# First layer's opening put in another order (loads, norms, evictions), with S5's chunk step in three operations in place of five

**Profiler page.** The page is one execution under the profiler, slowest core; times in us unless marked ns, Lnnn a source line. Parts: engine busy times, 40 slices in busy tenths (PEclk is TensorE's granted clock), DMA queues, the critical chain, the costliest instruction groups (busy, mean ns, idle before and its releaser), DMA issues.

```text
span 2170.9 us, 38301 instructions; the slowest of 8 cores (2161.8 to 2170.9 us)
## 1 busy us (share of the span) xinstructions
PE 1944.1 (90%) x13512; PEld 1068.9 (49%) x13512; DVE 1268.2 (58%) x2914; ACT 922.2 (42%) x1847; POOL 156.1 (7%) x203
## 2 busy tenths in 40 slices
PE   1257979997999999999998997997999999999997
PEld 0134435553555555555554643554455555555553
DVE  5674788883356357575554388888155524333347
ACT  3761554444437442525146474444444731211113
POOL 1012000100000011011001000000100000000000
PEclk9988989998999999999999998999999999999998
DMA  9876311111652237676437223110354232222214
GB/s 189 194 136 106 60 26 21 33 33 55 145 131 45 40 62 133 111 130 126 74 115 195 52 40 57 25 32 18 97 117 114 40 54 34 33 38 40 40 20 157
DMA packets 156460, 171.87 MB, mean 79 GB/s; under 512 B 7728, under 2 KB 151216, under 8 KB 156144
## 3 DMA queue, kind: packets, MB, share of 16 engines
q0 software_dynamic: 91728, 99.40, 28.9%
q1 hardware_dynamic: 31104, 50.71, 7.4%
q10 hardware_dynamic: 33440, 19.31, 3.4%
HBM read 225.32 MB, written 32.96 MB: 119 GB/s over the span
## 4 chain that ended last, share of the span: by engine, by line
PE 70%; DVE 16%; DMA 6%; issue 4%; ACT 2%; ACTq 0%; DVEq 0%; POOL 0%; POOLq 0%
PE ps L354 53%; DVE sb_arena L1250 12%; PE ps L355 8%; DMA sb_wts<-w_ada 3%; PE ps L580 3%; DMA sb_wts<-w_in 2%; PE ps L587 2%; PE ps L479 2%; PE ps L376 1%; DVE sb_aux L1250 1%; DVE sb_arena L816 1%; PE ps L512 1%; ACT sb_aux L664 1%; PE ps L365 1%; DVE sb_bA L816 0%
## 5 line engine op out<-in xcount | busy, mean ns | idle before, releaser
L354 PE MATMUL ps<-sb_hb,sb_wts 128*128 128x416 bf16 (+2 forms) x4480 | 908.2, 343 | 62.2 <-DMA sb_wts<-w_in 34.3
L354 PEld LDWEIGHTS ps<-sb_hb,sb_wts 128*128 128x128 bf16 x4480 | 432.7, 99 | 415.2 <-issue 87.0
L1312 DVE SCALAR_TENSOR_TENSOR sb_x<-ps,sb_mod,sb_x 128x416 f32<-128x416 f32 (+1 forms) x400 | 248.2, 641 | 169.8 <-PE ps L355 168.9
L354 PE MATMUL ps<-sb_bB,sb_wts 128*128 128x416 bf16 (+1 forms) x1680 | 334.8, 339 | 6.1 <-DVE sb_bB L1250 5.7
L354 PE MATMUL ps<-sb_bA,sb_wts 128*128 128x416 bf16 (+1 forms) x1680 | 332.3, 338 | 1.3 <-ACT sb_bA L1149 1.3
L1035 ACT ACTIVATE sb_tb<-ps 128x416 bf16<-128x416 f32 (+1 forms) x320 | 157.2, 514 | 340.4 <-PE ps L355 320.9
L354 PEld LDWEIGHTS ps<-sb_bB,sb_wts 128*128 128x128 bf16 x1680 | 164.8, 98 | 136.9 <-issue 9.8
L354 PEld LDWEIGHTS ps<-sb_bA,sb_wts 128*128 128x128 bf16 x1680 | 164.0, 98 | 129.6 <-issue 1.5
L355 PE MATMUL ps<-sb_hb,sb_wts 128*128 128x416 bf16 (+3 forms) x640 | 218.5, 341 | 0.0
L1250 DVE TENSOR_TENSOR sb_arena<-sb_arena,sb_s5c 128x512 f32<-128x512 f32 (+1 forms) x276 | 169.3, 645 | 14.7 <-DVE sb_bB L1250 0.5
L1000 ACT ACTIVATE sb_hb<-sb_x 128x416 bf16<-128x416 f32 (+1 forms) x200 | 94.5, 535 | 183.7 <-DVE sb_x L1312 137.8
(11 more groups left out here) (146 smaller groups left out, 1738.9 us busy)
## 6 DMA issues: line engine op xcount, KB each, us to landing
sb_wts<-w_ff POOLq DMA_DIRECT2D x64, 512.0 KB, 8.0
sb_wts<-w_ada POOLq DMA_DIRECT2D x48, 512.0 KB, 8.4
sb_wts<-w_in POOLq DMA_DIRECT2D x40, 512.0 KB, 8.2
sb_x<-xT SPq DMA_DIRECT2D x8, 1664.0 KB, 21.0
sb_wts<-tctab POOLq DMA_DIRECT2D x16, 640.0 KB, 4.3
xs<-sb_x SPq DMA_DIRECT2D x4, 1664.0 KB, 6.1
sb_x<-xs SPq DMA_DIRECT2D x4, 1664.0 KB, 19.4
yT<-sb_x SPq DMA_DIRECT2D x4, 1664.0 KB, 6.2
```

Of the source, the lines that this page charges most:

```text
L354: h.matmul(bank[:, 0:tn], lhsT=wts[:, s, k, 128 * mm:128 * mm + 128], rhs=bufk(src, k, t0, tn), start=(k == 0), stop=False)
L1312: done(h.scalar_tensor_tensor(out=x[:, m, 0:hc], in0=p[:, 0:hc], scalar=mod[:, gate + m, 0:1], in1=x[:, m, 0:hc], op0=ALU.mult, op1=ALU.ad ...
```

**Timings so far.**

| | before |
|---|---|
| time, median of 3 | 2180.89 us (2180.17 to 2181.43) |
| profiled execution, its own time | 2172.47 us |
| its span, slowest core | 2170.9 us (cores 2161.8 to 2170.9) |
| busy PE / DVE / ACT | 90% / 58% / 42% |
| TensorE busy in 50 to 100, 100 to 150, 150 to 200, 200 to 250 us | 13.6, 32.8, 30.7, 40.7 us of 50 |
| VectorE busy in the same | 32.8, 37.0, 27.3, 28.4 us |
| granted clock in the same | 1.00, 0.90, 0.73, 0.93 |
| PE busy in 300 to 350 and 500 to 550 us | 35.1 and 36.5 us, clock 0.83 in both |
| layer 1: PE waits at L512 / L587 / L552 | 13.1 / 11.3 / 4.6 us |
| a w_ada or w_in load, issue to landing | 8.4 / 8.2 us |
| a table load (tctab), issue to landing | 4.3 us |

**Task.**

```python
mod = silu(c) @ w_ada[l] + b_ada[l]                      # six vectors: sh1, sc1, gt1, sh2, sc2, gt2
h = rmsnorm(x, g_norm1[l]) * (1.0 + sc1) + sh1
pu, pv, ps, pga, pgb = split(h @ w_in[l])                # U, V, S, GA, GB
u = gelu(pu);  v = rmsnorm(gelu(pv), g_v[l])
y_a = u * causal_chunk_mix(v, w_spatial[l], b_spatial[l])
# S5: 64 groups, complex diagonal state; a_bar = exp(lam * dt)
#   h_t = a_bar * h_(t-1) + b_bar * ps_t;   y = Re(C h_t) + D * ps_t
z = gelu(y);  y_b = z * sigmoid(z @ w_glu + b_glu)       # GLU
merged = sigmoid(pga) * y_a + sigmoid(pgb) * y_b
x = x + gt1 * (merged @ w_out[l])
h = rmsnorm(x, g_norm2[l]) * (1.0 + sc2) + sh2
x = x + gt2 * (square(relu(h @ w_ff1[l])) @ w_ff2[l])
# outputs: rmsnorm(x), the last S5 states, and v of the samples
```

**Patch.** The opening: the modulation weights 4 to 11 of layer 0 leave the opening and the slot of their own that they used, and are interleaved with V, U, GA and GB, as layer 1 does with its last two. The x tiles 1 to 3 and the weights of S and V are loaded in a chain, each waiting for the one before. Table steps, norms and S evictions take another order on VectorE and ScalarE; tile 0's eviction is in two parts. The scan: `products` makes both multiplies of a step in one operation over 2 x 64 x n elements, from a table with the real parts and the signed imaginary parts, and the subtraction and the addition that followed are one addition, whose second operand is read with re and im swapped. In the first sweep n is 7 after its first step; the last block's end state is computed at the end of the second sweep. The number of pieces is 196 in place of 265, so they are dealt out anew: 72 ahead of `v_finish`, 16 to each half of U, 20 to each half of GA, 30 and then the rest beside GB. State copies start earlier in GA.

```diff
@@ -92,10 +92,8 @@
     for l in range(DEPTH):
-        ada = [] if l == 0 else [10, 11]
+        ada = list(range(4, 12)) if l == 0 else [10, 11]
         seq += [("S", l, 0), ("S", l, 1)]
-        if l == 0:
-            seq += [("ada", 0, b) for b in range(4, 12)]
         for name in ("V", "U", "GA"):
@@ -114,21 +112,6 @@
 SEQ = weight_sequence()
-
-
-def weight_slots():
-
-    out, n = [], 0
-    for name, l, b in SEQ:
-        if name == "ada" and l == 0 and b >= 4:
-            out.append(0)
-        else:
-            out.append(n % NWS)
-            n += 1
-    return out
-
-
-SLOT = weight_slots()
@@ -346,8 +329,8 @@
             used[0] += 1
-            e.wait_ge(w_ld[SLOT[n]], w_ld[SLOT[n]].at(key))
-            return SLOT[n]
+            e.wait_ge(w_ld[n % NWS], w_ld[n % NWS].at(key))
+            return n % NWS
@@ -414,16 +397,16 @@
                 ada(0, b)
-            slots = [weights(("S", 0, 0)), weights(("S", 0, 1))]
+            slots = [weights(("S", 0, 0))]
             for ti in UP:
-                s_tile(0, slots, ti, 0, 4)
+                m0 = 4 if ti < 2 else 2
+                s_tile(0, slots, ti, 0, m0)
                 if ti + 1 < 5:
                     stat(N, ti + 1)
-                if ti:
-                    ada(0, 3 + 2 * ti)
-                s_tile(0, slots, ti, 4, 8)
-                if ti < 4:
-                    ada(0, 4 + 2 * ti)
+                if ti == 0:
+                    slots.append(weights(("S", 0, 1)))
+                s_tile(0, slots, ti, m0, 8)
@@ -736,7 +719,7 @@
-        e.wait_ge(dve_done, dve_done.at(("state", l - 1, 31)))
+        e.wait_ge(dve_done, dve_done.at(("chn", l - 1)))
         e.wait_ge(act_done, act_done.at(("state", l - 1, 31)))
@@ -1114,8 +1097,8 @@
             for n, (m, ti) in enumerate(half_units("GA")):
-                if n >= 9 and n % 4 == 1:
-                    state_copy(l, (n - 9) // 4)
+                if n and n % 3 == 0:
+                    state_copy(l, n // 3 - 1)
                 t0, tn = TT[ti]
@@ -1123,8 +1106,8 @@
             for n, (m, ti) in enumerate(half_units("GB")[20 * half:20 * half + 20]):
-                if n % 2 == 0:
-                    state_copy(l, 8 + 10 * half + n // 2)
+                if n % 2 and 13 + 10 * half + n // 2 < 31:
+                    state_copy(l, 13 + 10 * half + n // 2)
                 t0, tn = TT[ti]
@@ -1184,16 +1167,29 @@
         advance(for_states, 3)
-        advance(for_features, 6)
+        advance(for_features, 1)
         norm_b(N, UP, 0)
...
         norm_squares(N, UP, 1)
-        for j in range(1, 5):
-            norm_root(N, UP, j)
-            norm_b(N, UP, j)
-            if j < 4:
-                norm_squares(N, UP, j + 1)
-                advance(for_states, (0, 2, 3, 2)[j])
+        advance(for_features, 1)
+        norm_root(N, UP, 1)
+        norm_b(N, UP, 1)
+        advance(for_features, 2)
+        norm_squares(N, UP, 2)
+        advance(for_features, 1)
+        norm_root(N, UP, 2)
+        advance(for_features, 1)
+        norm_b(N, UP, 2)
+        norm_squares(N, UP, 3)
+        advance(for_states, 2)
+        norm_root(N, UP, 3)
+        norm_b(N, UP, 3)
+        norm_squares(N, UP, 4)
+        advance(for_states, 1)
+        norm_root(N, UP, 4)
+        advance(for_states, 1)
+        norm_b(N, UP, 4)
+        advance(for_states, 3)
         for l in range(DEPTH):
@@ -1203,8 +1199,7 @@
             kernel_evac(l, 1)
-            for i in range(28, 32):
-                state_copy(l, i)
+            state_copy(l, 31)
             s5_out(l)
@@ -1326,14 +1321,12 @@
-        def s_evac(ti):
+        def s_evac(ti, m0=0, m1=8):
             t0, tn = TT[ti]
-            if ti == 0:
-                own(("gw", 0, 1, 7))
             if ti == 3:
...
                 e.wait_ge(act_done, act_done.at(("wc", 0, 1, 8)))
-            for m in range(8):
+            for m in range(m0, m1):
                 e.wait_ge(mm_done, mm_done.at(("S", 0, m, ti)))
@@ -1360,24 +1353,45 @@
             bc = lambda f, n: f.unsqueeze(2).unsqueeze(3).to_broadcast([128, 32, 2, n])
+            swap = lambda t: t[:, :, ::-1, :]
+            adv = s5c[:, 2:6, :].rearrange("p a g -> p (a g)").rearrange("p (c g r) -> p c g r", c=2, r=2)
+            imag = arena[:, 512:544]
+            step_re = adv[:, 0, :, 0]
+            def products(now, n):
+                last()
+                tt(arena[:, 512:1536].rearrange("p (c g b) -> p c g b", c=2, b=8)[:, :, :, 0:n],
+                   now.rearrange("p g r b -> p (g r) b")[:, :, 0:n].unsqueeze(1).to_broadcast([128, 2, 64, n]),
+                   adv[:].rearrange("p c g r -> p c (g r)").unsqueeze(3).to_broadcast([128, 2, 64, n]), ALU.mult)
             e.wait_ge(act_done, act_done.at(("Q", l, 7, 2)))
...
                 e.wait_ge(tab_st[i], tab_st[i].at(("tc", l)))
-            last()
+            if l:
+                e.wait_ge(sp_st, sp_st.at(l - 1))
+            last()
+            done(h.tensor_copy(out=imag, in_=A8I))
+            for ri in range(2):
+                done(h.tensor_copy(out=adv[:, 0, :, ri], in_=A8R))
+            last()
+            done(h.tensor_copy(out=adv[:, 1, :, 0], in_=imag))
+            done(h.tensor_scalar(out=adv[:, 1, :, 1], in0=imag, scalar1=-1.0, scalar2=None, op0=ALU.mult))
             done(h.tensor_copy(out=pair(Hs), in_=Qb[0]))
+            end = chn[:].rearrange("p (g r o) -> p g r o", g=32, r=2)
+            done(h.tensor_copy(out=end, in_=Qb[31][:, :, :, 3, 1:2]))
             yield
             for i in range(1, 32):
-                last()
-                tt(T13, Hs, bc(A8R, 8), ALU.mult)
-                yield
-                tt(T24, Hs, bc(A8I, 8), ALU.mult)
+                products(Hs, 8 if i == 1 else 7)
                 yield
...
                 last()
-                tt(Hs[:, :, 0, :], T13[:, :, 0, :], T24[:, :, 1, :], ALU.subtract)
-                tt(Hs[:, :, 1, :], T13[:, :, 1, :], T24[:, :, 0, :], ALU.add)
+                tt(Hs[:, :, :, 0:7], T13[:, :, :, 0:7], swap(T24)[:, :, :, 0:7], ALU.add)
                 yield
@@ -1385,33 +1399,27 @@
             yield
-            for b in range(1, 8):
+            for b in range(1, 7):
                 L = Hs[:, :, :, b:b + 1]
...
                 tt(Ta, L, Ta, ALU.add)
-                yield
                 last()
...
                 yield
-            if l:
-                e.wait_ge(sp_st, sp_st.at(l - 1))
-            last()
-            done(h.tensor_copy(out=chn[:].rearrange("p (g r o) -> p g r o", g=32, r=2), in_=Cc), ("chn", l))
+            last()
+            done(h.tensor_copy(out=Hs[:, :, :, 7:8], in_=Cc))
             yield
...
                 now, then = H2[i % 2], H2[(i + 1) % 2]
-                last()
-                tt(T13, now, bc(A8R, 8), ALU.mult)
-                yield
-                tt(T24, now, bc(A8I, 8), ALU.mult)
+                products(now, 8)
                 yield
@@ -1421,9 +1429,19 @@
                 last()
-                tt(then[:, :, 0, :], T13[:, :, 0, :], T24[:, :, 1, :], ALU.subtract)
-                tt(then[:, :, 1, :], T13[:, :, 1, :], T24[:, :, 0, :], ALU.add, ("state", l, i + 1))
+                tt(then, T13, swap(T24), ALU.add, ("state", l, i + 1))
                 yield
+            at_end = H2[1][:, :, :, 7:8]
+            last()
+            tt(Ta, at_end, bc(step_re, 1), ALU.mult)
+            tt(Tb, at_end, bc(adv[:, 1, :, 0], 1), ALU.mult)
+            last()
+            tt(end, end, Ta, ALU.add)
+            last()
+            tt(end[:, :, 0, :], end[:, :, 0, :], Tb[:, :, 1, :], ALU.subtract)
+            tt(end[:, :, 1, :], end[:, :, 1, :], Tb[:, :, 0, :], ALU.add, ("chn", l))
+            yield
@@ -1475,7 +1493,8 @@
                 n_tb[0] += 1
-                advance(chain, 1)
+                if n % 5:
+                    advance(chain, 1)
             u_gated(l, n_tb[0] - 1, *units[-1])
@@ -1555,25 +1574,32 @@
         for_states, for_features = gen_dve(e, h, 0, [("s", 1)]), gen_dve(e, h, 0, [("c", 1)])
-        advance(for_states, 3)
-        advance(for_features, 6)
+        advance(for_states, 4)
+        advance(for_features, 2)
         e.wait_ge(const_ld, const_ld.at("all"))
...
         norm(N, UP, 0)
+        advance(for_states, 1)
         advance(for_features, 2)
-        for ti in range(1, 5):
-            norm(N, UP, ti)
-            advance(for_states, (0, 1, 1, 2, 0)[ti])
-            s_evac(ti - 1)
-            if ti > 1:
-                modulation(0, 1 + 2 * ti)
-            modulation(0, 2 + 2 * ti)
-            advance(for_states, (0, 1, 2, 0, 0)[ti])
+        s_evac(0, 0, 4)
+        advance(for_features, 1)
+        norm(N, UP, 1)
+        advance(for_features, 1)
+        s_evac(0, 4, 8)
+        advance(for_features, 2)
+        norm(N, UP, 2)
+        s_evac(1)
+        advance(for_states, 1)
+        norm(N, UP, 3)
+        s_evac(2)
+        advance(for_states, 2)
+        norm(N, UP, 4)
+        advance(for_states, 2)
+        s_evac(3)
```

(26 more changed lines are left out.)

**Outcome.** The edit saved 2.5% of the run time.

The changed kernel takes 2127.72 us (median of 4 runs) where the kernel before takes 2180.99 us. The ratio is 0.9752, 95% interval 0.9732 to 0.9771, so it is faster by about 53 us. In some runs the cores of one die take several per cent longer at a lower granted clock; medians count such runs and ratios leave them out, so kernels are compared here by ratios and by stages of undisturbed executions. The profiled execution took 2124.74 us, against 2172.47 us before: stages read from these two account for some 47 of the 53 us.

What follows compares the result with a forecast made beforehand. The prediction took TensorE's waits in layer 0's opening and behind VectorE's scan steps in both layers as the recoverable time. Gains of 33 + 17 + 13 = 63 us, shaded to 59, gave 2122 us, range 2100 to 2146.

Steps and rivals of the forecast that it cites:

- the opening: Start of layer 0: late S evictions and modulation-weight waits cost TensorE 47 us, of which 38 would be gained.
- a scan step: VectorE, first sweep: three wider operations take about 2.55 us with gaps, in place of 3.06.
- the gap in layer 0: Between GB's halves: loads wait for GB's first half, TensorE idles about 9 us, and 2 us of gain remain.
- Modulations behind later stages: Eight layer 0 modulations move behind PE-bound stages; four of them, with their waits, cost 5 us there.
- the 24 steps ahead of the mixing scales: Scan on VectorE, before the mixing product: these steps shrink by 12 us.
- V's own work: Before the mixing product: V ends last once the scan shrinks, returning 9 us in layer 1 and 8 in layer 0.
- Behind GA: Layer 1: 18 scan steps take 49 us, under GB's 56, so the 11.3 us wait at the first state product goes.
- new waits: Whole kernel, no place named: the summed gain of 63 us is shaded to 59 for them.
- The strongest other side: Scan: wide multiply costs double per element, some 45 us more a layer, about 2215 us; slower given 0.04.

**Why the prediction was right, and where it was not.**

The forecast was 2122 us (2100 to 2146); measured were 2127.72. The direction and the range held. Of the terms, the largest, the opening, has the right size by luck, as half of it came from a place where nothing was expected; a scan step, the gap in layer 0 and U's end missed.

**The main cause.** The gain is waiting that left TensorE, whose busy time stayed at 1944 us, and most of it is in layer 0's opening, which ended at 208.2 us and ends at 170.3 (median of the cores). Two things made that, about alike. The first S tile ends 19.7 us sooner, at 88.9 us in place of 108.6, as its weights come sooner and TensorE starts on their first half. From there to the end of S it takes 81.4 us in place of 99.6, 18.2 less, as the eight modulation products and their loads are gone from between the tiles. With these moved behind later stages, and nothing else changed, the first tile ended at 108.7 us as before and the opening at 189.2, 19.0 sooner, yet the kernel gained only 0.2% (ratio 0.9978), as those products and a load that came late behind them cost most of it back. With the new order of loads, norms, tables and evictions as well, still on the old scan, the first tile ended at 86.7 us and the opening at 168.4, and the kernel's ratio was 0.9845. The scan in three operations is the other cause: alone it gave a ratio of 0.9862. It frees 6.6 to 7.2 us a layer at the mixing matrices and 11.4 in layer 1 before the first state product.

**Opening, 38 us forecast: 37.9 measured, for another reason.** The forecast took 38 of the 47 us that TensorE lost to late evictions (26.1) and to modulation weights (20.9), and held that the first S tile could not end much sooner, as loads carry that stretch, and that tiles then come at the pace of norms. The first two steps failed, and the third does at the fourth tile. The first tile gave 19.7 us. Before, the first S product stood 28.7 us, until 87.43, for both halves of S's weights, of which the first landed at 74.08 and the second at 87.19, with x tiles loaded beside them. Now it needs the first half alone. That one landed at 64.29 us, half a microsecond after the norm of tile 0 was done (63.75), since the next x tile was issued only at 64.36 and the second half at 74.70:

```profile
64.54 2.59 PE L337 MATMUL ps<-sb_hb,sb_wts 128*128 128x416 bf16 x7 [7.18 <-ACT sb_bB L647]
```

(The row names ScalarE, but the chain that ended last goes through this load.) The waits for late evictions did not shrink, 27.5 us now. And of the 20.9 us for modulation weights only 12.1 were between the tiles, 8.7 ahead of the first. Those 12.1 and the products' own 7.9 make 20, and moving the modulations gave 19.0. No run changed the order of loads alone, so what the new order of norms and table steps adds is not separated; with it (on the old scan) the third tile ends 37.2 us sooner than with the moved modulations alone (122.4 and 159.6), and at the fourth 16 of these are lost again. There TensorE stands for 21.3 us in the changed kernel, until VectorE has finished the last table steps and may evict:

```profile
146.19 3.01 DVE L799 TENSOR_TENSOR sb_tb<-sb_bA,sb_s5c 128x512 f32<-128x512 f32 x2
149.13 4.07 DVE L799 TENSOR_TENSOR sb_bA<-sb_bA,sb_s5c 128x512 f32<-128x512 f32 x2
153.12 1.75 DVE L799 TENSOR_TENSOR sb_tb<-sb_tb 128x512 f32<-128x512 f32 x1
154.98 0.69 DVE L799 TENSOR_TENSOR sb_tb<-sb_bA 128x512 f32<-128x512 f32 x1
158.50 3.58 DVE L1331 CAST sb_bA<-ps 128x416 bf16<-128x416 f32 x7 [2.82 <-ACT sb_arena L647]
...
159.23 2.59 PE L337 MATMUL ps<-sb_hb,sb_wts 128*128 128x416 bf16 x7 [21.26 <-DVE sb_bA L1331]
```

These are timelines of TensorE and VectorE in the changed kernel.

**Modulations behind later stages, 5 us forecast: 4.6 measured,** as GA with GB's first half took 91.0 us in place of 86.4 with the opening's change alone. Three of the eight products stand in that stretch, some 3 us of work; the rest went with a granted clock of 0.98 in place of 1.00. In the kernel with the carry pieces split and GpSimd's fill moved two cores kept a clock of 1.00, and there it took 89.5.

**A scan step, 2.55 us forecast: 2.72 measured.** The operations were sized well (1.09, 0.69 and 0.62 forecast; 1.092, 0.692 and 0.626 measured), but only 0.15 us of gaps were taken over from the old step, and the three waits of the new one leave 0.31. So the 24 steps ahead of the mixing scales save 8 us and not 12. The forecast that V's own work would then end last was wrong: in the chain that ended last VectorE's steps run without a break up to 264.8 us, and V's products had ended at 259.6. V to the first mixing product gave 14.0 us in both layers where 17 were forecast. The Trainium skill, in "VectorE: DVE Perf Modes", section "The TRN2 errata — SBUF-src ops pay a fixed extra latency per instruction", says that operations with SBUF sources pay a fixed cost each, so few large ones beat many small ones; the trace agrees as far as it goes: five operations of 687, 687, 692, 421 and 421 ns became three of 1092, 692 and 626, and a step of 3.06 us became 2.72.

**Behind GA, 11.3 us forecast in layer 1: 11.4 measured;** there the scan no longer ends last. **In layer 0, 2 us were forecast to remain, and 2.3 were lost.** The mechanism was foreseen: with the last two modulations ahead of the first S5 table and of GB's second half in three slots, those loads wait for GB's first half. Only its size was off: the gap grew by 11.3 us and not 9, as two loads queue one behind the other (5.33 us for the table, then 4.67 more for the weights), and GB's second half up to the first state product shrank by 9.0, not 11.3. With the two modulations and their loads left out the gap closed, the two stretches fell by 13.6 us together, and the kernel's ratio was 0.9673 (0.9614 to 0.9733) in place of 0.9752. With the old scan the same late load cost only 6.3 us, since the wait for the last state hid the rest. So opening and scan together gain less than the sum of both alone: 7.3 us less in this place.

**What was missed: U's end, 7.9 us in layer 1 and 3.3 in layer 0 on top of the modulations there,** against 4 us set aside for new waits. Putting the carry over the blocks into six long pieces moved VectorE work onto the last units of U. A unit with such a piece takes 2.68 us on VectorE where TensorE needs 1.95, TensorE falls idle, and its clock drops from 2.4 towards 1.2 GHz: in the changed kernel the granted clock is 1.00 from 1335 to 1345 us and 0.51 from 1345 to 1355, after four waits of 0.4 to 1.9 us. Over the row below it is 0.64, and it was 1.00 in the same stretch of the kernel before.

```profile
1341.50:1355.00 13.50, 7.85 (x39) 3.50 (x36) 11.84 (x36) 1.83 (x6) 4.93 (x3) 0.64 0.31 45
```

Cutting each carry piece in two and dealing the halves to other units took "last mixing product of U to the end of GB's first half" from 94.3 to 90.9 us in layer 0, the level of the new opening with the old scan (91.0), and from 94.3 to 91.4 in layer 1. Moving GpSimd's zero fill away from that place as well took layer 1 to 87.4, against 86.4 in the kernel before. So in layer 1 the long pieces are 2.9 of the 7.9 us by the medians and their meeting with the fill 4.0. The second step did not show in the kernel's time: in that execution the opening ended 1.2 us later, and in layer 0 the same stretch took 92.8 to 94.6 us on four cores, with no more idle time but at a granted clock of 0.94 to 0.96. Why the clock was lower there stays open.

The strongest other side, a wide multiply at double price per element, did not come: 1024 elements with both operands broadcast took 1.225 us, against 0.687 for 512. Its time was also summed wrongly: 45 us more a layer and 33 less for the opening would make 2238 us, and 2215 was stated.

**What to carry to other kernels.**

Joining operations in a scan saves their fixed parts, so count the waits that stay between them as well, and then deal the pieces out again by time and not by number: one piece must fit beside one unit of the engine that it runs with. When loads are moved into a rotation of few slots, write down for every load whose end frees its slot; two small loads in a row can make a large one wait for the stage just before it. A stall removed at one place may have been hiding another, so two changes measured alone need not add up. And when a forecast of a stage comes out right, look where in the stage the time went: here the total agreed to 0.1 us while half of it came from a tile that was held to be fixed.

**What the runs showed of the hardware.**

A VectorE float32 copy of 64 columns, 0.23 us by itself, took 3.59 us when it began together with GpSimd's fill (changed kernel with the carry pieces split), and at most 0.35 us there once the fill was moved away. It took 2.66 us in the changed kernel, where the fill ran from 1346.30 for 3.51 us and the copy began at 1347.23 and ended at about the fill's end (timelines of DVE and POOL, layer 1, changed kernel):

```profile
1346.29 0.45 DVE L1245 TENSOR_TENSOR sb_arena<-sb_arena,sb_s5c 128x64 f32<-128x64 f32 x2
1346.85 0.28 DVE L1245 TENSOR_TENSOR sb_arena<-sb_arena 128x64 f32<-128x64 f32 x1
1347.23 2.66 DVE L1410 COPY sb_arena<-sb_arena 128x64 f32<-128x64 f32 x1
...
1346.30 3.51 POOL L1708 MEMSET sb_aux<- 128x4096 bf16 x1 [38.31 <-PE ps L499]
```

The additions and multiplies beside the same fill kept their times (0.45 and 0.28 us). Beside GpSimd's own two-operand products it is the other way round: the VectorE multiplies in the opening above took 1.5 to 2.0 us each where they take 0.65, while these ran:

```profile
146.25 4.73 POOL L1663 TENSOR_TENSOR sb_x<-sb_x,sb_s5c 128x1024 f32<-128x1024 f32 x2 [44.24 <-DVE sb_bA L799]
151.12 3.21 POOL L1663 TENSOR_TENSOR sb_x<-sb_x 128x512 f32<-128x512 f32 x2
```

The five multiplies and subtractions took 3.01 + 4.07 + 1.75 = 8.83 us in place of some 3.3, on the path that set the opening's end; that was read from the trace and no run took it away. The Trainium skill, in "SBUF — State Buffer", section "Who interferes with whom", states this as a lock: a VectorE copy in a two-port mode and a GpSimd instruction exclude each other for a whole instruction, and a two-input VectorE operation meets only GpSimd's reads. Both halves agree with the numbers here; whether these copies run in such a mode no run here shows.
